# An S5 block loop with the scan inputs read before the slot sums, modulation products at the end of each block on a ring of four, and low weight halves made by GpSimd

### Which function is being tuned?

```python
def s5_direction(u, h0_re, h0_im, a_re, a_im, log_dt, b_re, b_im, c_re, c_im, reverse):
    lam = lax.complex(a_re, a_im); dt = jnp.exp(log_dt)[:, None]
    a_bar = jnp.exp(lam * dt)
    b_bar = ((a_bar - 1.0) / lam)[..., None] * lax.complex(b_re, b_im)
    bu = lax.complex(jnp.einsum('blgp,gnp->blgn', u, jnp.real(b_bar)),
                     jnp.einsum('blgp,gnp->blgn', u, jnp.imag(b_bar)))
    bu = bu.at[:, pos].add(a_bar * lax.complex(h0_re, h0_im))
    _, hs = lax.associative_scan(_scan_combine, (a_seq, bu), reverse=reverse, axis=1)
    y = (jnp.einsum('blgn,gpn->blgp', jnp.real(hs), c_re)
         - jnp.einsum('blgn,gpn->blgp', jnp.imag(hs), c_im))
    return y, jnp.real(hs[:, pos]), jnp.imag(hs[:, pos])

def modulation(cond, l):            # six vectors of 1024: sh1, sc1, gt1, sh2, sc2, gt2
    return jax.nn.silu(cond) @ w_ada[l] + b_ada[l]

# in mixer():
merged = jax.nn.sigmoid(gate_a) * y_a + jax.nn.sigmoid(gate_b) * y_b    # gate_a, gate_b = parts of h @ w_in
```

### What was edited?

VectorE reads the scan inputs from x before it reduces the slot sums, and ScalarE swaps the two results in that order. TensorE computes the modulation columns of a block after the block's outputs and before its gate tile, where they stood ahead of the turned outputs; blocks 12 to 15 do two of them (in the kernel before, blocks 2, 5, 8, 11, 12, 13 and 14). The raw modulation tiles have a ring of four, in memory of `K.hn` that this stage no longer reads. The low halves of the weight tiles in the loop move from VectorE to GpSimd, where each stands ahead of the output weights cc of block b-1; GpSimd's b is two above the b at which VectorE made the same tile.

```diff
--- before.py
+++ after.py
@@ -69,7 +69,7 @@
 X_FIRST, X_WIN, X_CTX = (0, X5 - 1), (1, NCX), (1 + NCW, 0)
 DOWN_PARTS = ((0, 8), (8, 8), (16, 6))
 RAW, PAIRS = 4, 3
-ADA_RAW, ADA_ROWS = 2, 4
+ADA_RAW, ADA_ROWS = 4, 4
 PASSES = ((0, 0), (0, 1), (1, 0))
 N_MOD = 6 * KT
 
@@ -288,17 +288,16 @@
 
 def ada_load(K, eng, n, raw):
 
-    depth = raw.shape[1]
-    if n >= depth:
-        eng.wait_ge(K.ada_used, n - depth + 1)
-    eng.dma_start(raw[:, n % depth, :, :], K.i["w_ada"][n]).then_inc(K.ada_in[n % ADA_RAW], 16)
+    if n >= ADA_RAW:
+        eng.wait_ge(K.ada_used, n - ADA_RAW + 1)
+    eng.dma_start(raw[n % ADA_RAW], K.i["w_ada"][n].rearrange("p (r j) c -> p r (j c)", j=2)).then_inc(K.ada_in[n % ADA_RAW], 16)
 
 
 def ada_products(K, pe, n, raw, out):
 
     pe.wait_ge(K.ada_in[n % ADA_RAW], 16 * (n // ADA_RAW + 1))
     for k in range(KT):
-        mm = pe.matmul(out, raw[:, n % raw.shape[1], k, :], K.cond[:, k, 0:1], start=k == 0, stop=k == KT - 1)
+        mm = pe.matmul(out, raw[n % ADA_RAW][:, k // 2, k % 2 * P:k % 2 * P + P], K.cond[:, k, 0:1], start=k == 0, stop=k == KT - 1)
     mm.then_inc(K.ada_used, 1)
 
 
@@ -1644,7 +1643,7 @@
 PAD = 32 - NCW
 GATES = 2 * KT
 T_RING = 5
-ADA_TWICE = (2, 5, 8, 11, 12, 13, 14)
+ADA_TWICE = (12, 13, 14, 15)
 ada_block = lambda b: ADA_FIRST + b + sum(t < b for t in ADA_TWICE)
 
 
@@ -1673,7 +1672,8 @@
         h = h_padded[:, 0:DG * NCW].rearrange("p (n c) -> p n c", c=NCW)
         fin, h0 = f("s5_first", [P, 2, G_S5]), f("h0", [P, 2, G_S5])
         tab = f("s5_records", [P, T_RING, 2, RECORD])
-        ada_raw = f("ada_raw_2", [P, ADA_RAW, KT, P])
+        unused = K.hn[:, :, :, :].bitcast(F32).rearrange("p a k t -> p (a k) t")
+        ada_raw = [unused[:, KT // 2 * i:KT // 2 * (i + 1), 0:2 * P] for i in range(ADA_RAW)]
         bank = K.ps("s5_banks", [P, 8, 512], st)
         x = bank[:, 0:3, :].rearrange("p b c -> p (b c)")[:, 0:DG * X_STRIDE].rearrange("p (d g c) -> p d g c", d=2, g=GB)[:, :, :, 0:X5]
         w_part = bank[:, 3, :].rearrange("p (g l c) -> p g l c", l=L5, c=P_S5)
@@ -1796,7 +1796,7 @@
                         next_tile()
                     if b + 3 < NB:
                         load_inputs(b + 3)
-                    for n in range(ada_block(b) + ADA_RAW, min(ada_block(b + 1) + ADA_RAW, N_ADA) if b + 1 < NB else 0):
+                    for n in range(ada_block(b) + ADA_RAW, min(ada_block(b + 1) + ADA_RAW, N_ADA)):
                         ada_load(K, sync, n, ada_raw)
                     if b >= 2:
                         store_outputs(b - 2)
@@ -1858,6 +1858,8 @@
                             if b:
                                 pool.wait_ge(s_wre, 2 * b - 1 + d)
                             input_weights(pool, wt[1][:, half(d), :, :], b, 1, d).then_inc(s_wim, 1)
+                    if b >= 3 and FIRST_GATES + b - 3 < GATES:
+                        split_low(K, pool, q0 + FIRST_GATES + b - 3 + PAIRS)
                     if b:
                         output_weights(b - 1)
                 pool.wait_ge(s_cc, NB)
@@ -1946,10 +1948,6 @@
                         chunk_inputs(b + 1)
                     pe.wait_ge(s_gate, min(FIRST_GATES + b, GATES))
                     if b >= 2:
-                        pe.wait_ge(s_ytc, b - 1)
-                    if b + 1 < NB:
-                        modulation(ada_block(b), ada_block(b + 1))
-                    if b >= 2:
                         turn_outputs(b - 2)
                     if b + 1 < NB:
                         kernel_rows(b + 1)
@@ -1961,6 +1959,7 @@
                         turn_weights(b + 2, 1)
                     if b:
                         pe.wait_ge(s_ytc, b)
+                    modulation(ada_block(b), ada_block(b + 1) if b + 1 < NB else N_ADA)
                     if FIRST_GATES + b < GATES:
                         gate(FIRST_GATES + b)
                 turn_outputs(NB - 2)
@@ -2037,10 +2036,10 @@
                     if b + 1 < NB:
                         own_inputs(b + 1)
                         weights(b + 1, 1)
+                    act.wait_ge(s_gt, b + 1)
+                    swap(gsw[:, :, :], gt[:, :, :]).then_inc(s_gsw, 1)
                     act.wait_ge(s_sums, b + 1)
                     swap(swapped[:, :, :], sums[:, :, :, 1]).then_inc(s_swapped, 1)
-                    act.wait_ge(s_gt, b + 1)
-                    swap(gsw[:, :, :], gt[:, :, :]).then_inc(s_gsw, 1)
                     rows(b)
                     if b and FIRST_GATES + b - 1 < GATES:
                         gate(FIRST_GATES + b - 1)
@@ -2117,7 +2116,6 @@
                             dve.tensor_tensor(px[:, rows, :, i, :], src, powers, ALU.mult)
                     dve.tensor_copy(split(ysum[:, :, SLOTS:SLOTS + 1]), dg(h0, b).unsqueeze(3))
                     dve.drain()
-                    dve.tensor_reduce(sums[:, :, :, :], px[:, :, :, :, :], AX.X, ALU.add).then_inc(s_sums, 1)
 
                     into = gd[:, :, 1:]
                     if b:
@@ -2127,6 +2125,7 @@
                         dve.tensor_copy(fin[:, d, blk(b)], x[:, d, :, X_FIRST[d]])
                         o = dve.tensor_tensor(split(gt[:, :, :])[:, d], x[:, d, :, X_WIN[d]:X_WIN[d] + NCW], field("sin", b)[:, d, :, 1:], ALU.mult)
                     o.then_inc(s_gt, 1)
+                    dve.tensor_reduce(sums[:, :, :, :], px[:, :, :, :, :], AX.X, ALU.add).then_inc(s_sums, 1)
                     if b:
                         states(b - 1)
                     if b + 2 < NB:
@@ -2141,8 +2140,6 @@
                     dve.drain()
                     dve.tensor_reduce(edge[:, :, :], ph[:, :, :, :], AX.X, ALU.add).then_inc(s_edge, 1)
                     join(b)
-                    if b and FIRST_GATES + b - 1 < GATES:
-                        split_low(K, dve, q0 + FIRST_GATES + b - 1 + PAIRS)
                     if b >= 2:
                         take_outputs(b - 2)
                     dve.wait_ge(s_esw, b + 1)
```

### Where does the old version spend its time?

One profiled execution on the slowest core, in us unless ns is written; L12 is line 12 of the kernel. 1 busy time (PEld: TensorE's weight loads), 2 busy tenths in 40 slices (PEclk: granted clock), 3 DMA queues, 4 the chain that ended last, 5 costly groups with the idle time before them and its releaser, 6 DMA issues. The chain is left out here.

```text
span 1369.9 us, 32301 instructions; the slowest of 8 cores (1348.8 to 1369.9 us)
## 1 busy us (share of the span) xinstructions
PE 1061.7 (78%) x11334; PEld 858.0 (63%) x11338; DVE 859.8 (63%) x2012; ACT 585.0 (43%) x1290; POOL 431.6 (32%) x531
## 2 busy tenths in 40 slices
PE   3602988787878788787898894878777868689997
PEld 1202666566656575566666664767667758579997
DVE  5975767556675647646532332977977647557764
ACT  3252265432644356333543323343533327366653
POOL 1593233123151322214151314865766310000000
PEclk9755999878988999978999997687988669799999
DMA  8703130000200020000222127566666336847774
GB/s 239 263 21 131 66 101 17 18 16 32 62 17 29 20 78 3 31 17 32 62 71 69 40 68 184 167 169 181 181 176 185 101 62 222 290 141 259 251 244 148
DMA packets 91117, 152.92 MB, mean 112 GB/s; under 512 B 24400, under 2 KB 60640, under 8 KB 90832
## 3 DMA queue, kind: packets, MB, share of 16 engines
q1 hardware_dynamic: 73408, 144.20, 34.2%
q10 hardware_dynamic: 16896, 5.24, 1.8%
q0 software_dynamic: 656, 1.42, 0.6%
HBM read 136.91 MB, written 13.93 MB: 110 GB/s over the span
## 5 line engine op out<-in xcount | busy, mean ns | idle before, releaser
L285 PE MATMUL bank<-hn,w_pair 128*128 128x396 bf16 (+5 forms) x2112 | 367.7, 325 | 13.5 <-DVE k_ch L1472 6.4
L285 PEld LDWEIGHTS bank<-hn,w_pair 128*128 128x128 bf16 x2112 | 207.6, 103 | 122.4 <-issue 37.0
L261 ACT ACTIVATE w_pair<-w_raw 128x1024 bf16<-128x1024 f32 x156 | 162.7, 1046 | 118.6 <-PE bank L285 27.5
L270 POOL TENSOR_TENSOR w_pair<-w_raw,w_pair 128x1024 bf16<-128x1024 f32 x43 | 91.6, 2131 | 327.2 <-ACT w_pair L261 326.5
L270 DVE TENSOR_TENSOR w_pair<-w_raw,w_pair 128x1024 bf16<-128x1024 f32 (+1 forms) x113 | 137.4, 1216 | 82.5 <-ACT w_pair L261 79.7
L285 PE MATMUL tail_bank<-hn,w_pair 128*128 128x192 bf16 x1056 | 91.5, 250 | 5.5 <-DVE hn L2380 4.4
L285 PEld LDWEIGHTS tail_bank<-hn,w_pair 128*128 128x128 bf16 x1056 | 88.7, 99 | 8.4 <-issue 7.9
L1848 POOL TENSOR_TENSOR cc<-c_signed,s_records 128x576 f32<-128x576 f32 x64 | 77.3, 1240 | 48.0 <-PE s_banks L1920 47.9
L1472 DVE SCALAR_TENSOR_TENSOR k_ch<-bank,conv_w_t,k_ch 128x128 f32<-128x128 f32 (+1 forms) x256 | 76.4, 353 | 18.5 <-ACT k_ch L1303 12.4
L1407 ACT ACTIVATE u<-bank 128x128 f32<-128x128 f32 x88 | 21.9, 278 | 150.0 <-PE bank L1240 149.5
L1472 DVE SCALAR_TENSOR_TENSOR v_ch<-bank,conv_w_t,v_ch 128x128 f32<-128x128 f32 (+1 forms) x256 | 76.9, 353 | 13.1 <-ACT v_ch L1303 5.9
(11 more groups left out here) (390 smaller groups left out, 2188.9 us busy)
## 6 DMA issues: line engine op xcount, KB each, us to landing
w_raw<-in_w_gu SPq DMA_DIRECT2D x44, 512.0 KB, 4.8
w_raw<-in_w_qkvz SPq DMA_DIRECT2D x32, 512.0 KB, 3.9
ada_raw<-in_w_ada SPq DMA_DIRECT2D x24, 512.0 KB, 6.8
ada_raw<-in_w_ada_rows SPq DMA_DIRECT2D x16, 512.0 KB, 5.9
w_raw<-in_w_down SPq DMA_DIRECT2D x16, 512.0 KB, 5.2
u_block<-scratch_u SPq DMA_DIRECT2D x16, 320.0 KB, 6.1
x_t<-in_x SPq DMA_DIRECT2D x8, 560.0 KB, 18.4
scratch_u<-k_ch ACTq DMA_DIRECT2D x16, 272.0 KB, 3.5
```

Source lines behind the costliest of these rows:

```text
L261: act.activation(K.w_pair[:, q % PAIRS, 0, 0:kt, :], K.w_raw[:, q % RAW, 0:kt, :], ACT.Copy).then_inc(K.w_high, 1)
L270: eng.tensor_tensor(K.w_pair[:, q % PAIRS, 1, 0:kt, :], K.w_raw[:, q % RAW, 0:kt, :], K.w_pair[:, q % PAIRS, 0, 0:kt, :], ALU.subtract).th ...
L285: mm = pe.matmul(out, K.w_pair[:, q % PAIRS, w, k, :], x(a, k), start=begin and i == 0, stop=end and i == n - 1)
```

### How long did it take before?

| what | value |
|---|---|
| time, median of 3 runs (lowest to highest) | 1374.92 us (1372.89 to 1377.5) |
| profiled execution: its time, and its span | 1371.41 us, 1369.9 us |
| spans of the eight cores | 1348.8 to 1369.9 us |
| mean granted TensorE clock of the cores | 0.856 to 0.875 |
| busy share of PE, DVE, ACT, POOL over the span | 78%, 63%, 43%, 32% |
| busy share of PE, DVE, ACT, POOL from 920 to 960 us (in the block loop) | 82%, 78%, 36%, 59% |
| granted TensorE clock in five stretches of 40 us from 880 us | 0.84, 0.74, 0.94, 0.85, 0.71 |
| from 870 to 1100 us: DVE busy with L270, 12 times | 14.8 us |
| from 870 to 1100 us: DVE idle before the copy L2088 until PE's turned outputs L1926 | 31.1 us, 7 times |
| from 870 to 1100 us: PE idle before L301 until a modulation tile landed | 15.7 us, 7 times |
| from 870 to 1100 us: PE idle before L1900 until the scan inputs L2128 were read | 18.8 us, 7 times |
| ACT read of a gate product L2016, high half L261 | 0.33 us, 1.05 us |

### What was expected?

The prediction took a serial ring of ScalarE, GpSimd and TensorE to bound twelve blocks at 17.3 us each: 19 us more, less 8 us back from block 13 and the loop's end, 11 us more, 1386 us, range 1370 to 1398 us.

### What happened to the run time?

The kernel now needs 3.3% more time.

The changed kernel takes 1416.47 us, the median of 4 runs; the kernel before took 1376.21 us beside it. The ratio is 1.0329, with a 95% interval of 1.0236 to 1.0422: the change makes the kernel slower by 3.3%. The ratio is not the quotient of the medians: it leaves out one slow run of each kernel (1422.09 and 1435.25 us) and takes in a fifth run of the changed kernel, 1432.62 us, without which it would be 1.030. The prediction was 1386 us, in a range of 1370 to 1398 us. The direction was right and the size was not.

What follows compares the result with a forecast made beforehand.

Steps and rivals of the forecast that it cites:

- The ring binds in twelve blocks: Block loop, twelve blocks that still split a tile: ScalarE, GpSimd and TensorE wait in series from gate product to gate product, 17.3 us.
- The half of it on ScalarE and GpSimd: From gate product to cc: gate product read 0.33 us, next high half 1.06, GpSimd's low half 2.13, output weights cc 5.0.
- A block takes 17.3 us in the ring, 19 us more over twelve blocks: Twelve blocks from block 2's chunk inputs to block 14's: 17.3 us each in place of 15.7, 19 us more.
- TensorE's clock: TensorE's part of each of the twelve blocks grows at the lower clock: 17.3 us taken in place of 17.1.
- The modulation, moved into the ring, adds 1.84 us to a block: Modulation now between kernel rows and gate product's end adds 1.84 us to the 5.8 us of that stretch.
- Block 13, without a gate tile, falls from 18.9 to 14 us: Block 13 of the loop, which has no gate tile: took 18.9 us and should take about 14.
- The end of the loop gains 3 us: End of the block loop, with its modulation behind the turned outputs: some 3 us gained.
- The earlier scan inputs gain nothing where the ring binds: VectorE's earlier scan inputs in the block loop: no gain where the serial waits of the three engines set the pace.
- The other side's case: Low half ready before GpSimd; VectorE's 13 us per block sets pace: 32 us gained, about 1335 us; faster by over 0.3%: 0.12.
- the 11 us forecast: Whole kernel: 19 us more in twelve blocks, 8 us back from block 13 and the loop's end: 11 us more, 1386 us.

### Why the direction was right and the size wrong

The main cause of the 3.3% is one order on GpSimd. The change makes GpSimd wait for ScalarE's high half of a weight tile before it makes the output weights cc, which TensorE's kernel rows need in the same block. This closes a ring: gate product, high half, low half, cc, kernel rows, outputs, modulation, next gate product. With the low half put behind cc and nothing else altered, the kernel took 1361.16 us, not 1416.47, and with the low halves back on VectorE 1355.16 us. So the change without this part is 1.2% faster than the kernel before. GpSimd's amount of work is not the cause: with the low half behind cc it is busy for the same time over twelve blocks (136.7 us, against 136.6 us), in 172 us and not 229.

Point by point:

- **The ring binds in twelve blocks: right.** The two kernels that opened it, by the low half behind cc and by the low half on VectorE, took 55 and 61 us less. The half of it on ScalarE and GpSimd was put at 0.33 + 1.06 + 2.13 + 5.0 us, 8.5 us, with some 0.9 us of copies and releases beside it. It measured 8.4 us from the end of a gate product to the kernel rows, all gaps included, as cc took 4.53 and not 5.0 us and steps overlap: 1.0 us less than was put down.
- **A block takes 17.3 us in the ring, 19 us more over twelve blocks: the step that failed.** It takes 19.3 us, 42.9 us more. The mis-sized term is TensorE's clock, for which the prediction allowed 0.2 us. From the kernel rows to the end of the gate product, modulation included, its rows at the full clock gave 7.6 us, and 10.0 to 11.1 us were measured, 2.4 to 3.5 us more; with the 1.0 us too much for the other half this makes the 2 us per block. TensorE waits 6.3 us for cc in every block. The kernel rows then run at the lower level (1.2 GHz) and take 1.96 us in place of 1.12, the outputs up to 1.95 in place of 1.11, and in about every second block the gate product takes 3.4 to 3.8 us in place of 2.15. With 48 unread products put into that wait the kernel rows took 1.12 us, a block 17.7 us and the kernel 1394.08 us: 22 us came back for more work. One turn of that kernel ran at the full clock throughout and took 16.1 us, 7.6 us of it from the kernel rows to the end of the gate product; in six of eleven turns the gate product still took 3.5 to 3.8 us, so the added products took away only a part of the clock's cost. The granted clock over the twelve blocks was 0.77 in the changed kernel and 0.89 with the added products. The Trainium skill, "TensorE: Matmul & The Clock Gate", in the section "Part 1: The HAM clock gate (the "warmup" mystery)", says that "the default state is throttled, and activity releases the throttle"; the trace agrees at the kernel rows, with 1.96 us after the wait and 1.12 us after the added products, but activity did not always keep the clock up: gate products of 3.4 to 3.8 us ran at the lower level with TensorE at work since the kernel rows.
- **The modulation, moved into the ring, adds 1.84 us to a block: right.** With the modulation back ahead of the kernel rows the kernel took 1389.17 us, 27 us less. Its twelve blocks took 208.1 and not 231.4 us, 1.9 us less each; the other 4 us lie outside them, where the four tiles of the last block are gone too. From the kernel rows to the end of the gate product it was 7.6 us, 2.4 to 3.5 us less than in the changed kernel, but not all of this counts: ScalarE read the gate product only 1.1 us after its end, since swaps and copies stand ahead of it in ScalarE's order. The ring then closes over ScalarE's order, which the prediction did not have. The low halves moved alone cost 1.2% (1388.8 us), with blocks of 17.1 us that close the same way.
- **Block 13, without a gate tile, falls from 18.9 to 14 us: right in kind.** It fell to 11.9 us.
- **The end of the loop gains 3 us: wrong.** It lost 9.8 us. The prediction took the last block to have two modulation tiles. It has four, they run at the lower clock for 13.8 us, and the turned outputs of block 14 and the outputs of block 15 stand behind them. With seven eighths of these products left out the kernel took 1412.08 us, 4.4 us less, and the stretch from block 15's chunk inputs to the last turned outputs 27.8 us in place of 34.4 and 35.7 on two cores. Below the products a wait of 4.8 us for the last Toeplitz block came up. What the four tiles cost in the kernel's time is not settled more closely than that.
- **The earlier scan inputs gain nothing where the ring binds: right.** With the modulation back ahead, the kernel with the new scan order and the ring of four (1389.17 us) is level with the one that has neither (1388.8 us).
- **The other side's case, that the ring does not bind and VectorE's work of about 13 us per block sets the pace: wrong for the change as it stands.** Its pace is about what came once the ring was open: 13.8 us per block with the low halves on VectorE (VectorE busy 149 of 165 us), 14.3 us with them behind cc.

The sum: the 11 us forecast, 24 us for the blocks at 19.3 and not 17.3 us, 12.8 us for the end, less 2 us for block 13 and 2.9 us for an earlier start, are 42.9 us; core 4 lost 42.7 us up to the end of the stage.

What stays open: how much of the gain in the kernel at 1355.16 us comes from the scan order and how much from the place of the modulation was not run apart. Nor is it shown why the clock falls in some gate products and not in others.

### What carries over to other kernels?

Before work moves to an engine that has time left, follow what it waits for and what stands behind it in that engine's order: a wait for a late product in front of an early one can tie three engines into a ring, and the busy shares will not show it. Place the moved work behind what others wait for. When a sum puts a new wait of some microseconds in front of TensorE in every block, take the work after it from rows at the lower clock, not from the fastest rows; look at each engine's own order for what stands ahead of its link in the ring; and count what the last block does by its own indices.

### What did the runs show of the hardware that was not expected?

- More work made the kernel faster. 576 products that nothing reads, placed in TensorE's waits, took 22 us off, and the granted clock over twelve blocks went from 0.77 to 0.89.
- The clock can fall while TensorE works. In the changed kernel TensorE resumed with the kernel rows at 1049.83 us; the granted clock was 0.5 until about 1055 us and then 1.0 through the gate product (2.15 us). In the next turn TensorE resumed at 1068.25 us; the clock rose at about 1072 us and was back at 0.5 from about 1075.8 to 1079 us, with no pause of TensorE over 0.2 us since 1068.25 us, and the gate product took 3.79 us.
- Keeping TensorE busy before the wait was not enough. With the modulation ahead again (1.92 us, near the end of 6.1 us of work without a pause), TensorE then stood still for 5.5 us before the kernel rows, and they took 1.96 us; with the added products it stood still for 2.5 us, and they took 1.12 us.
- GpSimd made a low half of 128 x 1024 in 2.12 us, as elsewhere in the kernel before (2.13 us), and VectorE in 1.23 us. It was VectorE that was held up: an operation of 128 x 16 (line 2093, which writes `k_rows`) that started at 1061.62 us, 0.23 us after GpSimd's low half, took 1.92 us and ended within 0.03 us of it, where it took 0.22 us in the turn before, with GpSimd idle. Why it was held up was not tested.
